# Two experts' rows as one tile of 128, with changed first stages and router order

## The chip, the cores and the metric

The kernel runs on one core of one Trainium2 chip. The metric is device time in microseconds (us): the median of the runs of one kernel. One further execution was profiled, and the rows below come from it.

## The reference

One layer of a streaming encoder on 512 tokens of 1024 features, all in float32:

```python
a = rmsnorm(h, g_mix)
z = a @ w_in            # gMLP u | gMLP v | c_q (384) | c_kv (256) | k_rope (64) | gate_a | gate_b
y_b = mla_branch(...)   # 8 heads: q = rmsnorm(c_q) @ w_uq; k, v = rmsnorm(c_kv) @ w_ukv; rotary part; softmax
y_a = gmlp_branch(...)  # 12 groups, a chunk-causal 128 x 128 matrix each
h = h + (sigmoid(gate_a) * y_a + sigmoid(gate_b) * y_b) @ w_out
m = rmsnorm(h, g_moe)
ids, wts = hierarchical_route(m, ...)   # best of 8 groups, then the best 2 of its 8 experts
h = h + moe_dispatch(m, ids, wts, w_e_gate, w_e_up, w_e_down)   # 64 SwiGLU experts, 1024 -> 256 -> 1024
h = h + sigmoid(rmsnorm(h, g_ple) @ w_ple_gate) * (p @ w_ple_proj)
out = rmsnorm(h, g_final)
```

512 tokens with two experts each are 1024 rows of work for 64 experts, 16 for one on average.

## The kernel before, in words

Every engine has a program of its own, written out by hand; semaphores order them. PE is the matrix engine, DVE the vector engine, ACT the scalar engine, POOL is GpSimd, and SP issues most DMAs. What an engine does next is fixed by the order of its program: an engine that waits holds up everything behind it.

A float32 product is made of three fast ones. ACT copies an operand to a rounded `hi` (`..._top` in the code), DVE forms the rest `lo = full - hi` (`..._rest`), and PE adds hi x hi, hi x lo and lo x hi (`product3`, L1653 to L1655).

**First stages.** ACT issues eight small DMAs (gains, rotary tables, biases, L664 to L671) before anything else. Then it takes the root of each of four row tiles `xs`, DVE scales them to `xn`, PE turns them (L1664), and ACT and DVE split them into `a_hi` and `a_lo`. PE computes five chunks of c_q and c_kv (`c_mm`) and the rotary key (`kr_mm`), each copied out by `c_out`. Then it turns the twelve spatial matrices `wsn` (L1691). After that come the heads' queries: two halves of `w_uq` (`uq_hi`), four products each, and two products each for the rotary part (`wpe`). These are followed by eight keys and eight values from `w_ukv` (`ukv_hi`), and by the scores of head 0. The second half of `w_uq` and both parts of `w_ukv` are split by ACT inside the loop that empties the queries' banks (`uq_top(1)` after the second bank, `ukv_hi` after the sixth and seventh), and DVE takes the rests between the rotary parts (`rope_parts`, `rope_rest`). `s_order`, `Q_BANKS` and the counts in the waits hold this order together.

**Middle.** Attention, the gates, gMLP, and the merged product `w_out`: weights come in units of 1 MB through three buffers.

**Router.** `second_gain(t)` adds the last product to `h` and scales it by the gain, PE turns it (`turn_second`), `m_top` and `m_rest` split it, and `route(t)` makes the logits. ACT also takes each row's root (`second_root`), scales the rows (`rows_scaled`), which SP writes to `m_rows` in HBM, and loads the table for the exponentials. DVE chooses experts and computes each row's rank in its expert. From these PE makes a table (`tab_mm`) that says, for each expert, which rows are in its 64 places. `tabs` holds the places in the result and `toks` the tokens, one column of 64 partitions for each expert; empty places hold a number out of bounds and move no row.

**Experts.** `expert_step` runs for 65 blocks: 64 experts and one block for an expert with over 64 rows. POOL copies the expert's column to `idx_x` (L595), gathers its rows from `m_rows` into `xg` (L601), 64 places, copies `idx_y` (L609) and scatters the result from `ysb` to `y_rows` (L614). PE turns the gathered rows with eight transposes into one bank (`turn_rows`, L1969). ACT and DVE split them into `xs2` (`rows_top` L940, `rows_rest` L1511), hi in columns 0 to 63 and rest in 64 to 127. `gate_up` is 16 matmuls (L1978, L1982), `fold_rows` adds the two column halves and turns them (L1990), `down` is 12 matmuls. Weights come through four buffers, 3 MB for an expert; SP issues a load when the block four back has been used:

```python
for u in range(NBUF):
    e = i * NBUF + u
    sp.wait_ge(gu_mm, e - (NBUF - 1))
    load_gate_up(e, u)
    sp.wait_ge(y_mm, e - (NBUF - 1))
    load_down(e, u)
```

Each step's weights take two `gate_up_top` on ACT (L927) and two `gate_up_rest` on DVE (L1498), one `down_top` (L950) and one `down_rest` (L1504). At the start, `extra_blocks` (16 small operations on DVE and one product) works out the 65th block.

Of the kernel before, what the change touches and what calls it, by code (L numbers as in the profile page):

```python
# [19 lines left out]
F32 = mybir.dt.float32  # L20
# [37 lines left out]
NBUF = 4  # L58
KB = 1024
# [6 lines left out]
def build(nc, x, p, g_mix, w_in, g_gv, w_spatial, b_spatial, w_gproj, g_cq, w_uq, g_ckv, w_ukv, w_mla_o, w_out,  # L66
          g_moe, w_router_g, b_router_g, w_router_e, b_router_e, w_e_gate, w_e_up, w_e_down, g_ple, w_ple_gate,
          w_ple_proj, g_final, cos_t, sin_t, out):
    with ExitStack() as ctx:
# [23 lines left out]
        wpe_hi = [at(f"wpe_hi{i}", (148, 144)[i], [P, 3, 4, ROPE], F32R) for i in range(2)]  # L93
        wc_hi = [at(f"wc_hi{c}", 104 + 4 * c, [P, ND, P], F32R) for c in range(5)]
        uq_hi = [at(f"uq_hi{i}", (138, 132)[i], [P, 3, 4, NOPE], F32R) for i in range(2)]
# [73 lines left out]
        at_rank = at("at_rank", 100.5, [P, 2, NT, CAP], F32R)  # L169
        number = at("number", 88, [P, 2, NT, NE], F32R)  # L170
        at_pos = at("at_pos", CONST + 12, [P, 2, NT, CAP], F32R)
        number_x = at("number_x", CONST + 14, [P, 2, NT, NX], F32R)
# [59 lines left out]
        tabs = small("tabs", [CAP, NE + NX], I32)  # L232
        toks = small("toks", [CAP, NE + NX], I32)
        idx_x = [small(f"idx_x{i}", [CAP, 1], I32) for i in range(2)]
        idx_y = [small(f"idx_y{i}", [CAP, 1], I32) for i in range(2)]
# [13 lines left out]
        bank = [ctx.enter_context(nc.psum_tensor(f"bank{i}", [P, S], F32)) for i in range(8)]  # L249
# [15 lines left out]
        W_KR, W_UQ, W_UKV = 6, 7, 11  # L265
# [131 lines left out]
        Q_BANKS = [5, 6, 7, 0, 5, 6, 7, 0, 5, 6, 7, 5]  # L397
# [125 lines left out]
        def _(pool):  # L523
# [62 lines left out]
            for b in range(2):  # L586
                pool.memset(xg[b][0:CAP], 0.0).then_inc(iota_ok, 1)
# [3 lines left out]
            def gather(e, u, i):  # L591

                b, n = u % 2, i * 2 + u // 2
# [7 lines left out]
                pool.indirect_dma_start(out=xg[b][0:CAP, :], out_offset=None, in_=m_dram[:, :],  # L601
                                        in_offset=bass.IndirectOffsetOnAxis(ap=idx_x[b][:], axis=0),
                                        bounds_check=last_row, oob_is_err=False).then_inc(xg_in[b], 16)

            def scatter(e, u, i):

                b, n = u % 2, i * 2 + u // 2
                past(pool, y_out[b], 16 * n)
                pool.tensor_copy(idx_y[b][:], tabs[:, bass.ds(e, 1)]).then_inc(iy_ok, 1)  # L609
                pool.wait_ge(iy_ok, e + 1)  # L610
                pool.wait_ge(y_sb, e + 1)
# [4 lines left out]
                                        in_=ysb[b][0:CAP, :], in_offset=None,  # L616
# [4 lines left out]
            for u in range(NBUF):  # L621
                gather(u, u, 0)
            with pool.Fori(1, NE // NBUF) as i:
                for u in range(NBUF):
                    gather(i * NBUF + u, u, i)
                    scatter((i - 1) * NBUF + u, u, i - 1)
            last = NE // NBUF - 1
            pool.wait_ge(toks_ok, 2)
            gather(NE, 0, last + 1)
            for u in range(NBUF):  # L630
                scatter(last * NBUF + u, u, last)
            scatter(NE, 0, last + 1)
            pool.wait_ge(y_out[0], 16 * (NE // 2 + EX))
            pool.wait_ge(y_out[1], 16 * NE // 2)
            pool.wait_ge(extra_ok, 1)
            extra_v = pool.value_load(extra_i[0:1, 0:1], min_val=0, max_val=NX)
            with pool.If(extra_v > EX):
                pool.sem_inc(block_free, 1)
                with pool.Fori(EX, NX - 1) as j:
                    n = j + NE  # L640
                    pool.tensor_copy(idx_x[0][:], toks[:, bass.ds(n, 1)]).then_inc(ix_ok, 1)
                    pool.tensor_copy(idx_y[0][:], tabs[:, bass.ds(n, 1)]).then_inc(iy_ok, 1)
                    pool.wait_ge(ix_ok, n + 1)
                    pool.wait_ge(iy_ok, n + 1)

                    pool.sem_inc(dma_go, 1)
                    pool.indirect_dma_start(out=xg[0][0:CAP, :], out_offset=None, in_=m_dram[:, :],
                                            in_offset=bass.IndirectOffsetOnAxis(ap=idx_x[0][:], axis=0),
                                            bounds_check=last_row, oob_is_err=False).then_inc(xg_in[0], 16)
                    pool.wait_ge(y_sb, n + 1)  # L650
# [4 lines left out]
                                            in_=ysb[0][0:CAP, :], in_offset=None,  # L655
                                            bounds_check=last_result, oob_is_err=False).then_inc(y_out[0], 16)
                    pool.wait_ge(y_out[0], j * 16 + 16 * (NE // 2 + 1))
# [4 lines left out]
        def _(act):  # L662
            with nc.allow_non_contiguous_dma(reason="gains, one per partition"):
                act.dma_start(gcq[:], g_cq[0].rearrange("(k p) -> p k", p=P)).then_inc(consts_in, 16)  # L664
                act.dma_start(gckv[:], g_ckv[0].rearrange("(k p) -> p k", p=P)).then_inc(consts_in, 16)
                act.dma_start(gvg[:], g_gv[0].rearrange("(k p) -> p k", p=P)).then_inc(consts_in, 16)
            act.dma_start(cosT[:], cos_t).then_inc(rope_in, 16)  # L667
            act.dma_start(sinT[:], sin_t).then_inc(rope_in, 16)
            act.dma_start(bsp[:], b_spatial[0:1].to_broadcast([P, NG, P])).then_inc(bias_in, 16)
            act.dma_start(bias[:, 0], b_router_g[0:1, :].to_broadcast([P, NGRP])).then_inc(bias_in, 16)  # L670
            act.dma_start(bias[:, 1:NGRP + 1], b_router_e[0:1].to_broadcast([P, NGRP, EPG])).then_inc(bias_in, 16)  # L671

            act.wait_ge(ident_ok, 1)

# [38 lines left out]
            def uq_top(half):  # L713

                arrived(act, PC_UQ + half)
                if half == 0:
                    act.wait_ge(x_mm, 2 * NT)
                else:

                    act.wait_ge(ws_mm, 3)  # L720
                act.activation(uq_hi[half][:], nope(piece(PC_UQ + half)), ACT.Copy).then_inc(w_top, 1)

            def wpe_top(half):
                act.wait_ge(wpe_ok, half + 1)

                if half:
                    act.wait_ge(kr_mm, 1)
# [33 lines left out]
            for b in range(3):  # L761
                act.wait_ge(ws_mm, b + 1)
                act.activation(wsT[:, 4 * b:4 * b + 4].rearrange("p g t -> p (g t)"), bank[1 + b][:], ACT.Copy)\
                    .then_inc(ws_sb, 1)
            for c in range(3, 5):
                c_top(c)
            wpe_top(0)
            rope_top(0)

            for a in range(16):  # L770
# [3 lines left out]
                if a == 1:  # L774
                    uq_top(1)
                if a == 2:
                    wpe_top(1)
                if a in (5, 6, 9, 10):
                    rope_top((5, 6, 9, 10).index(a) + 1)
                if a in (5, 6):  # L780
                    arrived(act, PC_UKV)
                    act.activation(ukv_hi[:, a - 5], piece(PC_UKV)[:, a - 5], ACT.Copy).then_inc(w_top, 1)
# [37 lines left out]
            softmax_exp(0)  # L820
            for hd in range(NH):
# [143 lines left out]
            def expert_step(i, u):  # L965
# [14 lines left out]
                if n != NS - 1:  # L980
                    rows_top(e + 1, nu % 2)
# [1130 lines left out]
```

## Time and profile before

| | us |
|---|---|
| median of 3 runs (lowest, highest) | 1243.83 (1242.47, 1245.26) |
| the profiled execution, its own time | 1243.48 |
| its span on the core | 1241.7 |
| outside the span | 1.78 |
| PE busy | 1167.4 (94%) |
| DVE busy | 855.3 (69%) |
| ACT busy | 760.0 (61%) |
| POOL busy | 470.6 (38%) |
| bytes moved by DMA | 279.34 MB, mean 225 GB/s |

The span runs from the first instruction to the last. Matmuls are pipelined, so PE's busy time includes time in which a matmul was only finishing. The first stages take 0 to about 139 us, the middle until 572, the router until 601, the experts until 1170, and the last stage until the end.

### The profile page before, as it was taken

What the parts mean: (1) busy time and instruction counts of PE and PEld (TensorE: products, weight loads), DVE (VectorE), ACT (ScalarE), POOL (GpSimd) and SP (SyncE); (2) the same over time, 40 slices, a digit from 0 to 9 for tenths busy, and PEclk for the clock granted to TensorE, in tenths of its full rate; (3) what the DMA queues carried; (4) which work ended last, traced back from release to release, by engine and by line L of the source; (5) the groups of instructions that cost most, each with busy time, mean ns of one, the idle gap of its engine ahead of it and who ended that gap; (6) DMA issues with size and microseconds to landing.
All of it is one profiled execution on the core that took longest, in us unless ns stands there. A gap on an engine that the chain in (4) does not pass through costs nothing.

```text
span 1241.7 us, 15691 instructions
## 1 busy us (share of the span) xinstructions
PE 1167.4 (94%) x5643; PEld 916.7 (74%) x5643; DVE 855.3 (69%) x976; ACT 760.0 (61%) x903; POOL 470.6 (38%) x307
## 2 busy tenths in 40 slices
PE   2978999999999999997499999999999999999997
PEld 1766768888888888887377777777777777777676
DVE  4487672233342523436899999999999999999784
ACT  4234474212332332225399999899998999998855
POOL 1002000000000401100368878877788788786100
PEclk8998999999999999999599999999999999999999
DMA  9100311333323224353589999999999999999531
GB/s 353 38 1 1 102 42 61 102 102 102 100 77 96 77 84 163 118 196 137 210 313 378 385 380 383 381 381 385 387 380 392 385 382 388 390 383 392 189 130 51
DMA packets 90168, 279.34 MB, mean 225 GB/s; under 512 B 17296, under 2 KB 51088, under 8 KB 64400
## 3 DMA queue, kind: packets, MB, share of 16 engines
q1 hardware_dynamic: 72480, 265.31, 56.1%
q0 software_dynamic: 10400, 8.42, 2.4%
q10 hardware_dynamic: 7248, 5.06, 1.3%
q8 instruction: 27, 0.44, 0.1%
q14 instruction: 13, 0.11, 0.0%
HBM read 283.19 MB, written 21.23 MB: 245 GB/s over the span
## 4 chain that ended last, share of the span: by engine, by line
PE 88%; DVE 6%; ACT 3%; issue 1%; ACTq 1%; DMA 1%; POOL 0%; POOLq 0%; SPq 0%; DVEq 0%
PE bank L1653 18%; PE bank L1655 18%; PE bank L1654 17%; PE bank L1978 10%; PE bank L1982 9%; PE bank L1969 5%; PE bank L1990 4%; PE bank L1747 1%; PE bank L1778 1%; PE bank L1871 1%; PE bank L1770 1%; ACTq L667 1%; PE bank L1647 0%; DVE piece_lo L1105 0%; PE bank L1749 0%
## 5 line engine op out<-in xcount | busy, mean ns | idle before, releaser
L1498 DVE TENSOR_TENSOR gu_lo<-gu,gu_hi 128x2048 fp32r<-128x2048 f32 x130 | 292.2, 2288 | 30.2 <-ACT gu_hi L927 30.1
L927 ACT ACTIVATE gu_hi<-gu 128x2048 fp32r<-128x2048 f32 x130 | 241.5, 1910 | 0.0
L1252 DVE TENSOR_TENSOR unit_lo<-unit_raw,unit_hi 128x2048 fp32r<-128x2048 f32 (+1 forms) x36 | 80.3, 2231 | 146.3 <-ACT unit_hi L817 146.3
L601 POOL DMA_INDIRECT xg<-m_rows,idx_x x65 | 132.8, 2043 | 67.0 <-PE bank L1969 63.6
L1504 DVE TENSOR_TENSOR dn_lo<-dn,dn_hi 128x2048 fp32r<-128x2048 f32 x65 | 148.2, 2281 | 1.1 <-ACT dn_hi L950 1.1
L817 ACT ACTIVATE unit_hi<-unit_raw 128x2048 fp32r<-128x2048 f32 (+1 forms) x36 | 65.5, 1820 | 127.7 <-PE bank L1655 127.7
L1978 PE MATMUL bank<-gu_hi,xs 128*128 128x512 f32 x520 | 137.5, 407 | 2.6 <-DVE xs L1511 2.6
L1982 PE MATMUL bank<-gu_lo,xs 128*128 128x512 f32 x520 | 129.1, 391 | 0.0
L609 POOL COPY idx_y<-tabs 64x1 int32 (+1 forms) x65 | 124.3, 1912 | 0.0
L950 ACT ACTIVATE dn_hi<-dn 128x2048 fp32r<-128x2048 f32 x65 | 124.2, 1910 | 0.0
L1982 PEld LDWEIGHTS bank<-gu_lo,xs 128*128 128x128 f32 x520 | 98.3, 189 | 20.6
L595 POOL COPY idx_x<-toks 64x1 int32 (+1 forms) x65 | 110.1, 1694 | 8.0 <-DVE toks L1454 7.9
L1978 PEld LDWEIGHTS bank<-gu_hi,xs 128*128 128x128 f32 x520 | 93.9, 191 | 20.3 <-DVE xs L1511 3.1
L1653 PE MATMUL bank<-dn_hi,hs 128*64 128x512 f32 x260 | 105.2, 404 | 1.5 <-DVE hs L1520 1.5
L1655 PE MATMUL bank<-dn_hi,hs 128*64 128x512 f32 x260 | 102.2, 393 | 0.0
L1654 PE MATMUL bank<-dn_lo,hs 128*64 128x512 f32 x260 | 101.9, 392 | 0.0
L574 POOL TENSOR_TENSOR uT<-uT,tmp 128x512 f32<-128x512 f32 x12 | 15.4, 1333 | 222.2 <-DVE tmp L1302 222.2
L962 ACT ACTIVATE ysb<-bank 64x512 f32<-64x512 f32 x130 | 69.8, 586 | 38.8 <-PE bank L1655 38.8
L614 POOL DMA_INDIRECT y_rows<-ysb,idx_y x65 | 60.8, 935 | 76.3 <-POOL idx_y L609 50.8
L1653 PE MATMUL bank<-a_hi,unit_hi 128*128 128x512 f32 x224 | 87.3, 390 | 0.0
L1655 PE MATMUL bank<-a_hi,unit_lo 128*128 128x512 f32 x224 | 87.2, 389 | 0.0
L1654 PE MATMUL bank<-a_lo,unit_hi 128*128 128x512 f32 x224 | 87.1, 389 | 0.0
(335 smaller groups left out, 2308.7 us busy)
## 6 DMA issues: line engine op xcount, KB each, us to landing
gu<-in_w_e_gate_dram SPq DMA_DIRECT2D x65, 1024.0 KB, 8.9
gu<-in_w_e_up_dram SPq DMA_DIRECT2D x65, 1024.0 KB, 14.1
dn<-in_w_e_down_dram SPq DMA_DIRECT2D x65, 1024.0 KB, 10.0
unit_raw<-in_w_in_dram SPq DMA_DIRECT2D x20, 1024.0 KB, 5.1
unit_raw<-in_w_gproj_dram SPq DMA_DIRECT2D x8, 768.0 KB, 4.3
unit_raw<-in_w_mla_o_dram SPq DMA_DIRECT2D x4, 1024.0 KB, 4.7
unit_raw<-in_w_out_dram SPq DMA_DIRECT2D x4, 1024.0 KB, 4.9
wpg<-in_w_ple_gate_dram SPq DMA_DIRECT2D x4, 1024.0 KB, 14.2
```

What stands on the lines that cost most here:

```text
L595: pool.tensor_copy(idx_x[b][:], toks[:, bass.ds(e, 1)]).then_inc(ix_ok, 1)
L601: pool.indirect_dma_start(out=xg[b][0:CAP, :], out_offset=None, in_=m_dram[:, :], in_offset=bass.IndirectOffsetOnAxis(ap=idx_x[b][:], axis=0),
L609: pool.tensor_copy(idx_y[b][:], tabs[:, bass.ds(e, 1)]).then_inc(iy_ok, 1)
L927: act.activation(gu_hi[b][:, :, c].rearrange("p r k n -> p r (k n)"), gu[u][:, :, c].rearrange("p r k n -> p r (k n)"), ACT.Copy).then_inc ...
L950: act.activation(dn_hi[u % 2][:], dn[u][:], ACT.Copy).then_inc(dn_top, 1)
L1498: dve.tensor_tensor(*(m[:, :, c].rearrange("p r k n -> p r (k n)") for m in (gu_lo[u], gu[u])), gu_hi[u % 2][:, :, c].rearrange("p r k n - ...
L1504: dve.tensor_tensor(dn_lo[u][:], dn[u][:], dn_hi[u % 2][:].bitcast(F32), ALU.subtract).then_inc(dn_rest, 1)
L1653: pe.matmul(dst, a_top, b_top, start=(start and n == 0), stop=False)
L1654: pe.matmul(dst, a_top, b_rest, start=False, stop=False)
L1655: ins = pe.matmul(dst, a_rest, b_top, start=False, stop=(stop and n == len(quads) - 1))
L1978: pe.matmul(bank[1 + b][:], xs2[b][:, k], gu_hi[b][:, :, k], start=(k == 0), stop=False)
L1982: ins = pe.matmul(bank[1 + b][:], xs2[b][:, k], gu_lo[u][:, :, k], start=False, stop=(k == ND - 1))
```

## The change

Experts. The rows of two experts (a pair, q) are gathered by one indirect DMA into 128 partitions of `xg`, 64 each, and scattered by one. `tabs` and `toks` have 128 partitions and 32 columns. PE turns a pair with eight transposes of 128 x 128 into `rows_bank`, two PSUM banks side by side, in the odd steps; `rows_top` and `rows_rest` take one expert's half of it in each step, with the same number of elements as before. The first four gathers read their column of `toks` directly, without a copy. `extra_blocks` runs before the first `gate_up_rest` and not after it. Matmuls of gate, up and down, the splits of their weights, and the loads from HBM and their order stay.

First stages. ACT loads the table of the root before the rows come, and issues the small DMAs later, in three groups. `uq_top(1)` and both `wpe_top` stand between the squares of the c chunks, `ukv_top` around the roots; DVE's rests follow. The spatial matrices are turned between the first queries. All eight keys come before the scores of head 0, and all eight values after them. `head_scores` waits for the rotary parts of its own head alone.

Router. On ACT `second_root(2)` moves ahead of `m_top(0)`, and `rows_scaled(0)` to `(3)` stand behind `second_root(3)`. On DVE the constants `iota8` and `second_gain(3)` move ahead of `m_rest(0)`. `at_rank` has 128 columns a row and not 64.

The diff, cut to its core:

```diff
+NP = NE // 2
-        at_rank = at("at_rank", 100.5, [P, 2, NT, CAP], F32R)
+        at_rank = at("at_rank", 90, [P, 2, NT, 2 * CAP], F32R)
-        tabs = small("tabs", [CAP, NE + NX], I32)
-        toks = small("toks", [CAP, NE + NX], I32)
+        tabs = small("tabs", [P, NP + NX], I32)
+        toks = small("toks", [P, NP + NX], I32)
+        rows_bank = ctx.enter_context(nc.psum_tensor("rows_bank", [P, 2 * S], F32))
...
+            def gather(q, b, n):
                 past(pool, xg_in[b], 16 * n)
-                pool.tensor_copy(idx_x[b][:], toks[:, bass.ds(e, 1)]).then_inc(ix_ok, 1)
-                pool.wait_ge(ix_ok, e + 1)
-                past(pool, xt_mm, e - 1)
+                if isinstance(q, int) and q < 4:
+                    rows = toks[:, q:q + 1]
+                else:
+                    rows = idx_x[b][:]
+                    pool.tensor_copy(rows, toks[:, bass.ds(q, 1)]).then_inc(ix_ok, 1)
+                    pool.wait_ge(ix_ok, q - 3)
+                past(pool, xt_mm, q - 1)
                 pool.sem_inc(dma_go, 1)
-                pool.indirect_dma_start(out=xg[b][0:CAP, :], out_offset=None, in_=m_dram[:, :],
+                pool.indirect_dma_start(out=xg[b][:], out_offset=None, in_=m_dram[:, :],
...
+            with pool.Fori(2, NP // 2) as i:
+                gather(i * 2, 0, i)
+                scatter(i * 2 - 3, 1, i - 2)
+                gather(i * 2 + 1, 1, i)
+                scatter(i * 2 - 2, 0, i - 1)
...
         def _(act):
-            with nc.allow_non_contiguous_dma(reason="gains, one per partition"):
-                act.dma_start(gcq[:], g_cq[0].rearrange("(k p) -> p k", p=P)).then_inc(consts_in, 16)
...
             act.wait_ge(ident_ok, 1)
+            act.activation(rstd[:, 2 * NT:2 * NT + 1], eps[:], ACT.Sqrt)
...
-            for c in range(4):
-                c_square(c)
+            gains_in()
+            c_square(0)
+            wpe_top(0)
+            uq_top(1)
+            c_square(1)
+            wpe_top(1)
+            rope_tables_in()
+            c_square(2)
+            biases_in()
+            c_square(3)
             c_root(0)
+            ukv_top(0)
             c_square(4)
             for c in range(3):
                 c_top(c)
+            ukv_top(1)
             c_root(1)
...
             second_root(0)
             second_root(1)
-            m_top(0)
-            m_top(1)
             second_root(2)
+            for t in range(NT):
+                m_top(t)
+            second_root(3)
             rows_scaled(0)
             rows_scaled(1)
-            m_top(2)
-            m_top(3)
-            second_root(3)
             rows_scaled(2)
             rows_scaled(3)
...
-            for c in range(4):
-                c_out(c)
+            c_out(0)
+            wpe_rest(0)
+            c_out(1)
+            uq_rest(1)
+            c_out(2)
+            wpe_rest(1)
+            c_out(3)
...
+            rope_parts(0, 7).then_inc(kr_mul, 1)
+            for k in range(2):
+                ukv_rest(k)
+            pe_parts(0)
+            rope_rest(0)
...
             second_gain(2)
+            link(dve.memset(iota8[:, 0:1], 0.0))
...
+            second_gain(3)
             m_rest(0)
             m_rest(1)
+            m_rest(2)
             second_inverse(2)
-            second_gain(3)
-            m_rest(2)
             m_rest(3)
...
+            extra_blocks()
             gate_up_rest(0, 0, 0)
-            extra_blocks()
...
+                    if half == 0 and j < 3:
+                        turn_spatial(j)
...
-            def turn_rows(e, b, fills):
+            def turn_rows(b, fills, read):
                 for k in range(ND):
-                    ins = pe.transpose(bank[0][:, CAP * k:CAP * (k + 1)], xg[b][0:CAP, k:D:ND],
-                                       ident[0:CAP, 0:CAP])
+                    ins = pe.transpose(rows_bank[:, P * k:P * (k + 1)], xg[b][:, k:D:ND], ident[:])
...
-                if n != NS - 1:
-                    turn_rows(e + 1, nu % 2, 16 * (ni * 2 + nu // 2 + 1))
+                if u % 2:
+                    turn_rows(nu // 2, 16 * (ni + 1), e + 1)
```

## Rows read from the trace of the kernel before

**Rows 1.** Windows: busy (instructions) of PE, PEld, DVE, ACT, POOL; clock, DMA share, GB/s

```profile
586.00:602.00 16.00, 2.39 (x13) 2.12 (x13) 14.01 (x32) 7.64 (x5) 2.61 (x3) 0.50 1.00 417
640.00:850.00 210.00, 210.00 (x1088) 158.39 (x1086) 197.20 (x172) 190.44 (x197) 167.61 (x100) 1.00 0.98 384
850.00:1130.00 280.00, 280.00 (x1446) 211.38 (x1446) 262.33 (x231) 255.05 (x264) 223.29 (x132) 1.00 1.00 386
```

**Rows 2.** Timeline: one turn in the router, two in the experts; start, duration

```profile
578.81 1.16 PE L1912 MATMUL bank<-ident,hn 128*128 128x128 f32 x8 [0.50 <-DVE hn L1339]
...
802.86 1.09 PE L1969 MATMUL bank<-ident,xg 64*128 64x64 f32 x8
...
811.38 1.09 PE L1969 MATMUL bank<-ident,xg 64*128 64x64 f32 x8
```

**Rows 3.** Groups by shape, 700 to 1100 us (47 blocks): busy, mean ns, idle before

```profile
L1498 DVE TENSOR_TENSOR gu_lo<-gu,gu_hi 128x2048 fp32r<-128x2048 f32 x95 | 213.6, 2288 | 24.0 <-ACT gu_hi L927 24.0
L601 POOL DMA_INDIRECT xg<-m_rows,idx_x x47 | 99.6, 2119 | 41.1 <-PE bank L1969 41.1
```

**Rows 4.** Landing of `gu`, issued 640 to 700 us, then 1050 to 1100 us

```profile
DMA to landing us min/median/max: 7.8/9.9/14.0
...
DMA to landing us min/median/max: 8.6/12.7/16.8
```

**Rows 5.** PE's waits from 30 to 130 us: in total, times, longest

```profile
PE bank L1653 <- DVE piece_lo L1105: 10.2, 2, 5.2
PE bank L1653 <- issue: 1.8, 1, 1.8
```

**Rows 6.** Chain that ended last, from 88 us: one matmul before, one after the clock rises

```profile
95.20 0.43 PE bank L1653
...
96.41 0.23 PE bank L1653
```

**Rows 7.** Timeline of the first 32 us

```profile
1.23 0.43 SPq L423 DMA_DIRECT2D gmxb<-in_g_mix_dram  x1
1.70 1.57 SPq L421 DMA_DIRECT2D xs<-in_x_dram  x3
3.31 4.62 SPq L425 DMA_DIRECT2D piece<-in_w_in_dram  x2
...
16.64 1.28 DVE L1148 SCALAR_TENSOR_TENSOR xn<-xs,rstd,gmxb 128x1024 f32<-128x1024 f32 x1
...
31.75 0.80 PE L1653 MATMUL bank<-a_hi,wc_hi 128*128 128x512 f32 x1 [1.56 <-DVE a_lo L1111]
```

**Rows 8.** From DMA issue to landing: `gmxb`, `xs` (four), `piece` (five), `gvg`, in this order

```profile
DMA to landing us min/median/max: 6.5/6.5/6.5
...
DMA to landing us min/median/max: 3.7/7.9/9.0
...
DMA to landing us min/median/max: 14.0/17.6/19.2
...
DMA to landing us min/median/max: 15.7/15.7/15.7
```

**Rows 9.** Timeline of the router

```profile
575.83 2.17 ACT L909 ACTIVATE hn<-hn,rstd 128x1024 f32<-128x1024 f32 x2
...
587.10 0.44 ACT L931 ACTIVATE prob<-prob 128x288 f32<-128x288 f32 x1 [1.50 <-DVE prob L1404]
...
598.60 0.69 DVE L1442 TENSOR_TENSOR at_rank<-iota_r,r_of 128x512 fp32r<-128x512 f32 x1
```

**Rows 10.** Timeline of the first expert blocks

```profile
601.22 2.12 POOL L595 COPY idx_x<-toks 64x1 int32<-64x1 int32 x1 [7.92 <-DVE toks L1454]
...
605.41 0.42 POOL L595 COPY idx_x<-toks 64x1 int32<-64x1 int32 x1
...
609.83 0.80 PE L1978 MATMUL bank<-gu_hi,xs 128*128 128x512 f32 x1 [1.41 <-DVE xs L1511]
...
616.50 1.09 PE L1969 MATMUL bank<-ident,xg 64*128 64x64 f32 x8
```

More of the change, by code:

```diff
@@ L58 @@
 NBUF = 4
+NP = NE // 2
+NPX = NP + EX
 KB = 1024
@@ L773, in _ @@
                 act.activation(dst, bank[1 + a % 4][:], ACT.Copy).then_inc(qkA_sb, 1)
-                if a == 1:
-                    uq_top(1)
+                if a < 3:
+                    spatial_out(a)
                 if a == 2:
[L777 to L782, printed above, removed]
+                    for c in range(3, 5):
+                        c_top(c)
+                if a in (5, 8, 11, 13):
+                    rope_top((5, 8, 11, 13).index(a))
             def softmax_exp(hd):
@@ L961, in result_out @@
                 for half in range(2):
[L962 removed]
+                    ins = act.activation(ysb[b][CAP * h:CAP * (h + 1), 512 * half:512 * (half + 1)],
+                                         bank[6 + half][0:CAP, :], ACT.Copy)
                 ins.then_inc(y_sb, 1)
@@ L1194, in _, with ukv_rest, pe_parts @@
                 c_rest(c)
-            wpe_rest(0)
-            dve.wait_ge(rope_in, 32)
-            dve.wait_ge(kr_mm, 1)
-            rope_parts(0, 7).then_inc(kr_mul, 1)
-            dve.wait_ge(ws_sb, 3)
-            dve.memset(wsT[CHUNK:P, :, 0:CHUNK], 0.0).then_inc(ws_zero, 1)
-            uq_rest(1)
-            wpe_rest(1)
-            rope_rest(0)
+            def ukv_rest(k):
+                weight_rest(W_UKV + k, rest_of(PC_UKV)[:, k], piece(PC_UKV)[:, k], ukv_hi[:, k])
+            def pe_parts(d):
+                dve.wait_ge(qkD_mm, d + 1)
+                rope_parts(d + 1, Q_BANKS[d]).then_inc(qkD_sb, 1)
             def value_out(n):
@@ L1211, in value_out @@
                     .then_inc(qkD_sb, 1)
-            for d in range(4):
-                dve.wait_ge(qkD_mm, d + 1)
-                rope_parts(d + 1, Q_BANKS[d]).then_inc(qkD_sb, 1)
-                if d in (1, 2):
-                    weight_rest(W_UKV + d - 1, rest_of(PC_UKV)[:, d - 1], piece(PC_UKV)[:, d - 1], ukv_hi[:, d - 1])
-                if d:
-                    rope_rest(d)
-            value_out(0)
-            rope_rest(4)
-            for n in range(1, 4):
-                value_out(n)
+            dve.wait_ge(rope_in, 32)
+            dve.wait_ge(kr_mm, 1)
+            rope_parts(0, 7).then_inc(kr_mul, 1)
[3 more added lines that the diff above has]
+            rope_rest(0)
+            pe_parts(1)
+            rope_rest(1)
+            pe_parts(2)
+            rope_rest(2)
+            pe_parts(3)
             def maxima(hd):
@@ L1260, in _ @@
             maxima(0)
+            value_out(0)
+            value_out(1)
+            rope_rest(3)
+            value_out(2)
+            value_out(3)
+            rope_rest(4)
             for n in range(4, 8):
@@ L1977, in gate_up @@
                 for k in range(ND):
-                    pe.matmul(bank[1 + b][:], xs2[b][:, k], gu_hi[b][:, :, k], start=(k == 0), stop=False)
+                    pe.matmul(bank[GB[b]][:], xs2[b][:, k], gu_hi[b][:, :, k], start=(k == 0), stop=False)
                 for k in range(ND):
```

235 lines of the change are left out of this document (123 added, 112 removed).

## The prediction

> **What bounds the kernel now.** I read the stages first, by windows over the span, then in each stage the view that shows its limit. In the experts PE is busy without a break at full clock, and DVE for 94% and ACT for 91% of the same time [rows 1]. The turns of two successive blocks stand 8.52 us apart [rows 2], and they stand so all through the stage, so PE sets the pace. But it is not alone. A block needs 3 MB of weights, 3.146 MB in decimal, and 16 rows of 4 KB in and out on average, 0.131 MB: 3.277 MB, which every 8.52 us is 385 GB/s. The DMA engines are busy 98% of the time from 640 to 850 and 100% from 850 to 1130, at 384 and 386 GB/s [rows 1]. And the queue in front of them grows: the slowest weight load takes 14.0 us to land early in the stage and 16.8 late [rows 4]. ACT wants a block's gate and up about two blocks after their issue, 17.04 us. So the stage began with 3 us to spare and ends with 0.2. The reader is to see here two limits at the same height: taking work off PE alone can't give much.
>
> DVE waits 24.0 us in 47 blocks for ACT's `gu_hi` [rows 3], 0.51 us a block, so its own floor is 8.52 - 0.51 = 8.01 us.
>
> In the first stages it is different. The DMAs are idle there after 36 us, and PE waits for splits that ACT and DVE do late: 10.2 us in two waits for weight rests, and 1.8 us before the first query [rows 5]. After each long wait the granted clock is at the lower level, a matmul's step is 0.43 us and not 0.23 [rows 6], for 12 matmuls after the first wait and 13 after the second. Before that, PE's first product starts at 31.75 us, though DVE's chain towards it starts only at 16.64 [rows 7]: ACT issues eight DMAs before it takes the first root. The middle, 139 to 572 us, is PE without a gap and nothing in it changes, so what the first stages gain is carried through.
>
> **The change, part by part.** The sum is made against the profiled execution, 1243.48 us (span 1241.7 and 1.78 around it), 0.35 us under the median of the runs.
>
> *Start, -8.0.* With the root's table loaded early and the DMAs out of ACT's way, the first `xn` waits for its row tile, 3.7 us after issue [rows 8], and for `gmxb`: issued at 1.23 [rows 7], landing 6.5 later [rows 8], 7.7 us. That is 8.9 us before 16.64. The other row tiles are issued by 3.27 and take at most 9.0, so the last is there by 12.3, where its turn at the new pace comes at about 14; the second comes a little late, which I put at 0.9. The first piece of w_in, issued at 3.31 and 14.0 on its way, is there at 17.3 and is needed at about 18. So -8.0. Ends: -10 if the row tiles come sooner without the small DMAs beside them, -4 if tiles and piece hold the chain.
>
> *Gains issued late, +1.* DVE waits for the three gain vectors ahead of `c_out(0)`. They are now issued after `uq_top(0)`, at about 28 us in the new time, into a queue that the pieces fill until about 34. The slowest took 15.7 us [rows 8]. Behind this wait stand, in turn, `c_out(0)`, `wpe_rest(0)`, `c_out(1)`, `uq_rest(1)`, `c_out(2)`, about 7 us, and PE needs the square of the third chunk at about 47. If the gains land by 40 it costs nothing, and if they take 15.7 us again, 44 + 7 - 47 = 4. I take 1.
>
> *First stages, -17.* The splits of w_uq's second half and w_ukv now stand in time in which ACT and DVE waited for PE's chunks. The two waits of 10.2 go. With them goes the slow clock: 25 matmuls at 0.20 us more, and the first of each stretch, 5.4. The 1.8 before the first query goes too, since the spatial turns stand between the queries. Together 17.4. What is late next: the keys need DVE's `ukv_rest(1)`, behind `rope_parts(0)` at about 89 in old time, where PE comes to them at 96.5; and the scores of head 0 need `rope_rest(1)`, ready about 101, where PE comes at 107. Both are covered. I take 0.4 off for the banks that values and last keys share. Ends: -10 if one of the two splits is still late, -17.4.
>
> *Router, +2.* `rows_scaled` for four tiles now stands in one piece behind the last root, 4 x 1.08 [rows 9], where two of them lay in a gap of ACT. That makes the table load and the exponential 2.1 us later on ACT's side; before, ACT waited 1.50 for DVE there [rows 9]. DVE gains nothing from its constants moved ahead, for it then waits for the exponential: +0.6. `at_rank` is 1024 columns and not 512, +0.69 by its row [rows 9], and `tabs` in two parts +0.2. SP waits for `hn_ok` ahead of the second block's load, so about 10 MB are issued 6 us later and are still moving when the first gather comes: +0.5. Sum +2.0; ends 0 and +5.
>
> *Start of the experts, -1.* The first gather loses its copy of 2.12 us [rows 10]. That gives nothing: PE's first expert product starts at 609.83 when DVE has done `gate_up_rest`, `extra_blocks` and `rows_rest`, and these three have the same sum in the new order. The second block's turn at 616.50, 1.09 us [rows 10], falls away: -1.0. The new gather has 128 places and half of the fixed cost for each block; before its turn it has two blocks' time.
>
> *Expert blocks, -4.* PE turns a pair in eight transposes. Eight transposes of 128 x 128 took 1.16 us with their tail, eight of 64 rows 1.09 [rows 2], so one turn in two goes, 0.5 us a block, and PE would run at 8.0. DVE's floor is 8.01. ACT, DVE and PE do the rest of their work unchanged. What remains is the DMA: where it is already busy all the time nothing is gained, 0 of 280 us from 850 to 1130, and from 640 to 850 the idle 2%, 4.2 us [rows 1]. At the start of the stage the queue is empty and blocks may run at 8.0 until the 3 us of slack are used, but that only brings the same bytes forward. Ends: 0 if the 98% were no idle time, -9 if the transfers ran at 384 / 0.98 = 392 GB/s all through, 490 us x (1 - 384.6 / 392).
>
> *End, 0.* The last scatter and the last stage stay.
>
> Sum: -8.0 + 1 - 17 + 2 - 1 - 4 = -27. 1243.5 - 27 = 1216.5.
>
> **Rivals.** *The DMA isn't the bound.* From 586 to 602 us, with many loads in the queue, the same kind of load ran at 417 GB/s [rows 1]; at that rate a block's bytes take 7.86 us, and DVE's 8.01 decides. 60 blocks x 0.51 = 31 in place of 4: 1190. Against it: the landing times grow, which they could not at a demand of 385 if 417 were to be had beside the gathers, scatters and new issues. The Trainium skill, in "DMA: Bandwidth & Descriptors", section "Bandwidth", gives 425 GB/s for a 16 MB read on a core alone; by that a block would take an estimated 7.7 us and this rival would hold. The same section has about 358 GB/s as the share of one core at the HBM, by which a block could not be under an estimated 9.2 us; the 8.52 us here rule that out. The trace lies between the two.
>
> *The gains or the pieces are late,* as above: +4 for the gains or +4 for the start, 1221, and 1225 with both.
>
> *Only the first stages count and the router costs more.* If the gather waits behind the late loads as long as weight loads do, up to 5 us, and the stage gives 0: 1223.
>
> *Slower.* POOL becomes the bound of the experts. It is busy 167.61 of 210 us [rows 1], 6.8 a block, 13.6 a pair. The commands are halved in number, so at equal price a pair takes 6.8, at double price for double rows 13.6, both under 17.04. A gather took 2.119 us [rows 3]. It decides from commands 2.5 times as dear; each further us costs 32 us over the stage, and 0.85 us beyond it makes up the 27 and the kernel is slower. At three times the price a pair would take 20.4: (20.4 - 17.04) x 32 = 107, less the 23 from outside the blocks, 1327. For it speaks that a copy of 64 numbers took 2.12 us beside a long DVE instruction and 0.42 beside short ones [rows 10], so POOL's prices are not its own. The Trainium skill's page "SBUF — State Buffer", section "SBUF: two separate sides", says that such a DVE instruction locks GpSimd out for as long as it lasts; by that, an indirect DMA would wait for an instruction and not pay for rows, which is why this case is put low.
>
> **How the numbers follow.** Chances: the forecast with its own ends (1208 to 1221) 0.62; late gains, pieces or gather (1221 to 1230) 0.20; the DMA not the bound (1188 to 1200) 0.13; slower 0.03; a change that does nothing 0.02, spread around before. Predicted 1216.5. The range 1203 to 1228 leaves out the 0.13, the 0.03 and the edges. A measurement of this kernel can tell about 0.2%, 2.5 us, from no change. Faster 0.95, same 0.02, slower 0.03.
>
> **What would show it.** Right: the first product at about 24 us; no wait of PE over 2 us between 60 and 120; the first turn of head 0 at about 118 and not 142.5; between first logits and first gather 1 to 2 us more than before; turns of pairs about 16.9 us apart, DMA share 1.00 from the start of the stage, and waits of ACT for `gu` that were not there. Wrong: turns 16.1 us apart with landing times that stay; PE's ones product late behind `c_out`; gathers that land after PE asks for them.

## The result and the profile after

The changed kernel takes 1200.79 us, median of 4 runs (1199.16 to 1204.42), against 1244.03 of the kernel before (1242.47 to 1245.26, 4 runs on the same chip). The ratio is 0.9657, 95% interval 0.9632 to 0.9682: 43 us faster. The forecast was 27 us faster, with 1203 to 1228 as the range. The profiled execution took 1201.27 us, its span is 1198.4.

Milestones cut the difference of the spans, 1241.7 - 1198.4 = 43.3, into four parts; the last column has the terms of the prediction that belong to each:

| at | before | after | moved | this part | forecast |
|---|---|---|---|---|---|
| first product | 31.75 | 21.25 | -10.5 | -10.5 | -8 |
| first turn of the router (end of the middle) | 571.87 | 544.28 | -27.6 | -17.1 | +1 - 17 |
| second block's gate-up product | 619.01 | 595.71 | -23.3 | +4.3 | +2 - 1 |
| end of the span | 1241.7 | 1198.4 | -43.3 | -20.0 | -4 |

One term is far off: the expert blocks. The first stages come from this timeline, in the columns of [rows 7]; `xn` stood at 16.64 before, and the first product at 31.75:

```profile
6.53 1.28 DVE L1168 SCALAR_TENSOR_TENSOR xn<-xs,rstd,gmxb 128x1024 f32<-128x1024 f32 x1 [0.23 <-DMA gmxb<-in_g_mix_dram]
...
21.25 0.80 PE L1690 MATMUL rows_bank<-a_hi,wc_hi 128*128 128x512 f32 x1 [1.56 <-DVE a_lo L1131]
```

The first `xn` waits for `gmxb` as expected, but that lands 1.2 us sooner. The waits of PE in [rows 5] are gone: from 30 to 130 us it waits for no other engine. The granted clock over the first 139 us is 1.00, where it was 0.91. Head 0 is turned at 114.76 where it was 142.55.

The windows of the changed kernel in the experts, in the columns of [rows 1]:

```profile
640.00:850.00 210.00, 205.27 (x1039) 157.57 (x1039) 206.00 (x181) 200.84 (x208) 100.51 (x52) 1.00 1.00 404
850.00:1090.00 240.00, 228.20 (x1151) 174.77 (x1151) 229.64 (x202) 224.05 (x232) 99.64 (x56) 1.00 0.99 394
```

The DMA engines had been busy for 98 to 100% of the time at 384 to 386 GB/s [rows 1]. Now they are busy for 99 to 100% of it and move 404 and 394. The turns of pairs on PE's timeline (start, duration), early and late, answer to [rows 2]:

```profile
617.01 1.04 PE L2011 MATMUL rows_bank<-ident,xg 128*128 128x128 f32 x8
632.93 1.04 PE L2011 MATMUL rows_bank<-ident,xg 128*128 128x128 f32 x8
...
793.16 1.04 PE L2011 MATMUL rows_bank<-ident,xg 128*128 128x128 f32 x8
...
1093.20 1.04 PE L2011 MATMUL rows_bank<-ident,xg 128*128 128x128 f32 x8
```

The pairs stand 15.92 us apart at first, 7.96 a block, and (793.16 - 617.01) / 11 = 16.01 up to 793. From there on they stand (1093.20 - 793.16) / 18 = 16.67 apart. Over the stage that is 0.31 us a block less than the 8.52 of before, about 19 us for some 60 blocks. Two limits follow each other. These groups by shape from 700 to 1090 answer to [rows 3], and the waits from 640 to 1100 (in total, times, longest) show the second limit:

```profile
L1534 DVE TENSOR_TENSOR gu_lo<-gu,gu_hi 128x2048 fp32r<-128x2048 f32 x95 | 213.4, 2288 | 12.2 <-ACT gu_hi L946 11.5
L946 ACT ACTIVATE gu_hi<-gu 128x2048 fp32r<-128x2048 f32 x94 | 174.9, 1909 | 17.7 <-DMA gu<-in_w_e_up_dram 16.9
L609 POOL DMA_INDIRECT xg<-m_rows,idx_x x24 | 54.3, 2263 | 32.9 <-PE rows_bank L2011 19.5 <-POOL idx_x L603 13.4
```

```profile
ACT gu_hi L946 <- DMA gu<-in_w_e_up_dram: 16.9, 31, 1.3
```

Until about 780 us DVE and PE have next to no slack (118.89 and 118.72 busy of the 120 us from 650 to 770); later ACT waits for the up weights, nearly all of the 31 times. A gather of 128 places costs POOL 2.26 us where one of 64 cost 2.12 [rows 3], and there are half as many. With the scatters at 1.74 us and not 0.92, POOL is busy 100.51 us of the 210 and not 167.61 [rows 1]. The landing of `gu` issued from 640 to 700, from 900 to 1000 and from 1050 to 1100, to be set beside [rows 4]:

```profile
DMA to landing us min/median/max: 9.1/11.7/14.6
...
DMA to landing us min/median/max: 8.6/13.6/18.7
...
DMA to landing us min/median/max: 8.9/12.8/17.9
```

In the router, PE's and ACT's timeline:

```profile
544.28 1.94 PE L1954 MATMUL bank<-ident,hn 128*128 128x128 f32 x16
546.06 1.06 PE L1954 MATMUL rows_bank<-ident,hn 128*128 128x128 f32 x8
548.14 0.31 PE L1964 MATMUL bank<-wrs,m_hi 128*128 128x144 f32 x1 [1.02 <-DVE m_lo L1380]
...
551.34 0.47 PE L1964 MATMUL bank<-wrs,m_hi 128*128 128x144 f32 x1
...
552.62 1.97 PE L1954 MATMUL bank<-ident,hn 128*128 128x128 f32 x8
...
563.52 0.44 ACT L950 ACTIVATE prob<-prob 128x288 f32<-128x288 f32 x1 [1.26 <-DVE prob L1434]
...
576.30 1.92 PE L1684 MATMUL bank<-number,at_rank 128*128 128x64 f32 x8 [2.76 <-DVE at_rank L1472]
...
584.97 1.94 PE L2011 MATMUL rows_bank<-ident,xg 128*128 128x128 f32 x8 [6.75 <-DMA xg<-m_rows,toks]
```

PE waits 1.02 us for a left-over ahead of the router's products, and from 550.6 on it is at the lower clock: 0.47 and not 0.31 us for a product, 1.97 for the turn of the last tile that took 1.16 [rows 2]. From the first turn to the exponential it is 19.2 us where it was 15.2.

### The profile page after: what moved, and what is told of

It reads as the page before. It is cut to its first block, busy times and chain, and to the rows that moved or that the text cites. A ratio compares the mean times of both kernels' runs of the same rounds, so it can differ in the third digit from the quotient of the medians.

```text
span 1198.4 us, 14824 instructions
## 1 busy us (share of the span) xinstructions
PE 1130.0 (94%) x5387; PEld 896.4 (75%) x5387; DVE 854.5 (71%) x978; ACT 760.8 (63%) x903; POOL 276.3 (23%) x175
## 4 chain that ended last, share of the span: by engine, by line
PE 67%; DMA 17%; DVE 8%; ACT 4%; issue 3%; SPq 1%; POOLq 0%; DVEq 0%; ACTq 0%
DMA gu<-in_w_e_up_dram 14%; PE bank L1692 13%; PE bank L1690 13%; PE bank L1691 13%; PE bank L2019 5%; PE bank L2023 4%; DVE gu_lo L1534 4%; PE rows_bank L1690 3%; PE rows_bank L1691 3%; PE rows_bank L1692 3%; ACT gu_hi L946 2%; PE rows_bank L2011 2%; PE bank L1821 1%; PE rows_bank L1795 1%; PE bank L2031 1%
## 5 line engine op out<-in xcount | busy, mean ns | idle before, releaser
L1534 DVE TENSOR_TENSOR gu_lo<-gu,gu_hi 128x2048 fp32r<-128x2048 f32 x130 | 291.9, 2287 | 12.6 <-ACT gu_hi L946 11.7
L621 POOL DMA_INDIRECT y_rows<-ysb,idx_y x33 | 56.7, 1719 | 260.6 <-ACT ysb L981 260.6
L2031 PEld LDWEIGHTS bank<-fold,gs 128*128 128x128 f32 x520 | 71.4, 197 | 8.8 <-ACT gs L964 0.4
L609 POOL DMA_INDIRECT xg<-m_rows,idx_x x29 | 65.5, 2257 | 37.1 <-PE rows_bank L2011 19.5
L1690 PE MATMUL bank<-a_hi,unit_hi 128*128 128x512 f32 x176 | 68.6, 390 | 0.0
L1691 PE MATMUL bank<-a_lo,unit_hi 128*128 128x512 f32 x176 | 68.5, 389 | 0.0
L1692 PE MATMUL bank<-a_hi,unit_lo 128*128 128x512 f32 x176 | 68.5, 389 | 0.0
L2031 PE MATMUL bank<-fold,gs 128*128 128x64 f32 x520 | 68.0, 274 | 0.3 <-ACT gs L964 0.3
L579 POOL TENSOR_TENSOR uT<-uT,tmp 128x512 f32<-128x512 f32 x12 | 15.4, 1333 | 222.2 <-DVE tmp L1333 222.2
```

Of the source, the lines that this page charges most:

```text
L1534: dve.tensor_tensor(*(m[:, :, c].rearrange("p r k n -> p r (k n)") for m in (gu_lo[u], gu[u])), gu_hi[u % 2][:, :, c].rearrange("p r k n - ...
L1690: pe.matmul(dst, a_top, b_top, start=(start and n == 0), stop=False)
L1691: pe.matmul(dst, a_top, b_rest, start=False, stop=False)
L1692: ins = pe.matmul(dst, a_rest, b_top, start=False, stop=(stop and n == len(quads) - 1))
L2031: ins = pe.matmul(bank[3 + b][:, CAP * m:CAP * (m + 1)], gs[b][:, c:FE * (m // 2 + 1):2], fold[:], start=True, stop=True)
```

## The experiments

Two theories of the expert stage. **A:** the 385 GB/s of the kernel before was only what its pace asked for, and the pace was TensorE's alone. **B:** 130 small indirect DMAs (65 gathers, 65 scatters) held the capacity at 385, and 66 in their place raised it. All ratios are to the kernel before on the same chip.

**TensorE's relief alone.** In the kernel before:

```diff
-                for k in range(ND):
+                for k in range(ND // 2):
                     ins = pe.transpose(bank[0][:, CAP * k:CAP * (k + 1)], xg[b][0:CAP, k:D:ND],
```

> The kernel before, but the turn of a block's rows does only four of its eight transposes (half of the row features are left unturned, so the products use old data). All 130 row DMAs stay at 64 rows. The turn took 1.03 to 1.09 us, so TensorE loses about 0.52 us a block and its own work falls from 8.52 to about 8.0 us, the size it has in the changed kernel. Theory A (the 385 GB/s of the kernel before was only what TensorE's pace asked for): the blocks fall to 8.0 to 8.3 us as in the changed kernel, 60 x 0.2 to 0.5 us = 12 to 30 us gained, near 1243.8 - 20 = 1224, and the stage moves 393 GB/s or more. Theory B (130 small row DMAs held the capacity at 385 GB/s, fewer of them raised it): blocks stay at 8.45 or more, at most 4 us gained, 1240, and the gate-up loads land later and later with the scalar engine waiting for them.

Measured 1252.43 us, ratio 1.0065 (1.0048 to 1.0082): slower than before. Both theories missed. The first blocks ran as A says, 8.09 us apart at 393 GB/s (640 to 700 us), with all 130 small DMAs in place. Then the rows came late. PE's turns, then the waits from 650 to 1090:

```profile
672.76 0.66 PE L1969 MATMUL bank<-ident,xg 64*128 64x64 f32 x4
...
681.96 0.62 PE L1969 MATMUL bank<-ident,xg 64*128 64x64 f32 x4 [1.04 <-DMA xg<-m_rows,idx_x]
```

```profile
ACT ysb L962 <- DMA y_rows<-ysb,idx_y: 24.3, 22, 2.2
...
PE bank L1969 <- DMA xg<-m_rows,idx_x: 18.9, 12, 3.0
```

and POOL has no free moment between its instructions:

```profile
671.44 2.24 POOL L595 COPY idx_x<-toks 64x1 int32 x1
674.49 2.18 POOL L601 DMA_INDIRECT xg<-m_rows,idx_x  x1 [0.81 <-POOL idx_x L595]
676.67 2.01 POOL L609 COPY idx_y<-tabs 64x1 int32 x1
679.52 0.92 POOL L614 DMA_INDIRECT y_rows<-ysb,idx_y  x1 [0.85 <-POOL idx_y L609]
680.45 1.87 POOL L595 COPY idx_x<-toks 64x1 int32 x1
```

A block costs POOL two copies, two issues and two waits of 0.8 us for its own copy to be seen, 8.5 to 9 us. Why it became slower than the kernel before shows in POOL's scatters over the whole execution, before and here (group by line: busy, mean ns, idle before):

```profile
L614 POOL DMA_INDIRECT y_rows<-ysb,idx_y x65 | 60.8, 935 | 76.3 <-POOL idx_y L609 50.8
...
L614 POOL DMA_INDIRECT y_rows<-ysb,idx_y x65 | 118.3, 1820 | 70.5 <-POOL idx_y L609 48.2
```

The same scatter of 64 places took twice as long (from 650 to 1090 us 1.86 and not 0.92). There the four instructions of a block, copies included, came to 7.06 us on average and not 6.80, with the two waits to 8.7, and from 640 us to the end of the experts the turns stood 8.69 us apart. A third theory, **C:** with TensorE at 8.0 us, POOL's chain is the bound, and the pairs free both at once.

**POOL relieved as well, then POOL alone.** The kernel before_half_turns, with

```diff
-                pool.tensor_copy(idx_x[b][:], toks[:, bass.ds(e, 1)]).then_inc(ix_ok, 1)
-                pool.wait_ge(ix_ok, e + 1)
+                pool.sem_inc(ix_ok, 1)
...
-                                        in_offset=bass.IndirectOffsetOnAxis(ap=idx_x[b][:], axis=0),
+                                        in_offset=bass.IndirectOffsetOnAxis(ap=toks[:, 1:2], axis=0),
```

and the same edit with all eight transposes.

> The kernel before with four of eight transposes a block, as in before_half_turns (1252 us, the rows landing after TensorE asked for them), and now without GpSimd's copy of the gather's index: each gather takes a fixed column of indices (the rows of one expert every time). The copy and the wait behind it are 2.0 + 0.8 us of the 8.5 us that GpSimd spent on a block there. If GpSimd's own chain is what made that kernel slower, the blocks now come 8.09 us apart, as its first ones did: 60 x (8.52 - 8.09) = 26 us below the kernel before, 1218 to 1222. If it is the time that a small row DMA takes to land (7.0 to 7.9 us), it stays at 1245 to 1252.

> The kernel before with all eight transposes, and only GpSimd's copy of the gather's index taken out (fixed column, rows of one expert). If TensorE alone set the 8.52 us of the kernel before, GpSimd's relief is worth nothing by itself: 1243 (the first gather 2 us earlier at most: 1241). If GpSimd's chain was already costing time in it, blocks below 8.5 us and 1235.

With half the transposes it took 1226.86 us, 0.9863 (0.9848 to 0.9878), 25.6 us below before_half_turns, so C holds. The edit takes away the copy and also gathers the rows of one expert every time, which are fewer: the small DMAs moved 5.63 MB from 650 to 1090 us and 6.97 in the kernel before. That this alone brought the rows in earlier is not borne out: in full_no_copy, with the same fewer rows, a gather landed in 7.8 us at the median, as in the kernel before. With all eight transposes it took 1243.36, 0.9993 (0.9984 to 1.0002): nothing. TensorE and POOL both stood at 8.5 us a block in the kernel before, and relief of one alone was worth nothing, or less. PE's turns of half_no_copy, early and late, ten and nine blocks apart, then its windows:

```profile
656.91 0.65 PE L1967 MATMUL bank<-ident,xg 64*128 64x64 f32 x4
...
737.77 0.65 PE L1967 MATMUL bank<-ident,xg 64*128 64x64 f32 x4
...
984.55 0.65 PE L1967 MATMUL bank<-ident,xg 64*128 64x64 f32 x4
...
1059.11 0.66 PE L1967 MATMUL bank<-ident,xg 64*128 64x64 f32 x4
```

```profile
650.00:770.00 120.00, 120.00 (x595) 89.02 (x593) 118.47 (x105) 113.11 (x119) 96.54 (x46) 1.00 1.01 395
900.00:1090.00 190.00, 187.39 (x913) 137.77 (x912) 182.12 (x158) 174.27 (x184) 117.67 (x69) 1.00 0.99 391
```

8.09 us a block and, late, 8.28. The 5 to 9 us by which it missed its expectation are these late blocks: ACT waits 28 times, 18.1 us, for the up weights. With all 130 small DMAs, if fewer bytes in them, the memory gave 395 and 391 GB/s. So 385 was no ceiling, against B; but neither was the pace TensorE's alone, as A had it.

**TensorE's old time in the changed kernel.** Each pair turned twice:

```diff
-                for k in range(ND):
+                for k in list(range(ND)) * 2:
                     ins = pe.transpose(rows_bank[:, P * k:P * (k + 1)], xg[b][:, k:D:ND], ident[:])
```

> The changed kernel with each pair's eight transposes done twice: TensorE has 0.9 us more a pair (0.44 a block), 15.93 + 0.9 = 16.8 us a pair, with half the row DMAs. If TensorE is the bound of the first 11 pairs (16.01 apart) and the DMA of the last 19 (16.63 apart), the first lose 0.8 us each and the last about 0.2: 9 + 4 = 13 us, 1214, the scalar engine's waits for gate-up loads (16.9 us before) fall to near 2 us, and the loads land in 8 to 14 us as in the kernel before. If the DMA were the bound all through, it would cost nothing: 1201.

Measured 1217.97 us, 0.9789 (0.9773 to 0.9805), 17 above the changed kernel where 13 were expected. Its windows:

```profile
650.00:770.00 120.00, 118.71 (x626) 92.57 (x625) 113.44 (x103) 110.32 (x114) 40.96 (x29) 1.00 0.98 385
900.00:1090.00 190.00, 188.01 (x990) 146.60 (x989) 180.04 (x158) 174.86 (x181) 62.76 (x45) 1.00 0.99 391
```

Pairs stand 16.87 us apart all through and ACT's waits for weights are gone. With TensorE slow again, halving the row DMAs is worth 17.04 - 16.87 = 0.17 us a pair at most. It does show in the landing: from 650 to 1090 up weights land in 11.1 us at the median, where in the kernel before, at nearly this pace, it was 14.2.

**No gathers.** The changed kernel, each gather replaced by an increment of its semaphore; the experts then compute on rows of zeros.

```diff
-                pool.indirect_dma_start(out=xg[b][:], out_offset=None, in_=m_dram[:, :],
...
+                pool.sem_inc(xg_in[b], 16)
```

> The changed kernel without its 33 gathers of rows (the rows stay zero; the scatters stay). Every theory gives the 5 us between the index and the first turn. Theory A (capacity near 395 GB/s whatever the row DMAs do): the late blocks, 16.63 us a pair at 394 to 398 GB/s, lose only the gathered bytes, 1 to 2 per cent, 3 to 5 us: in all 8 to 10 us, 1192. Theory B (each row DMA holds the others up): pairs fall to the 15.93 us of TensorE all through, 19 x 0.7 = 13 us more than A's smaller part: in all 17 to 19 us, 1183.

Measured 1188.21 us, 0.9552 (0.9536 to 0.9568), between the two. The first turn came 5.6 us earlier, but the first product only 0.8, since it then waited 6.21 us for DVE. The pairs kept 15.97 us to the end ((1095.95 - 616.96) / 30); the windows of this kernel:

```profile
650.00:770.00 120.00, 118.70 (x601) 90.84 (x600) 118.96 (x106) 116.30 (x121) 40.91 (x23) 1.00 1.00 402
900.00:1090.00 190.00, 188.24 (x954) 144.45 (x954) 188.59 (x168) 184.43 (x193) 65.48 (x35) 1.00 1.00 402
```

402 GB/s was the demand here, and up weights still landed in 11 us. The late 394 of the changed kernel is thus a limit that the gathers take part in, and not by their bytes alone: those are 2% (0.94 of 48.9 MB from 650 to 770), which makes the demand at this pace 410. A piece of B is right: with the gathers the stream stopped at 394, without them it carried 402.

**The parts.** Three runs: the changed kernel with the first stages of the kernel before (pairs_and_router_only); the kernel before with the new start only (start_only); the changed kernel with the old order of the eight small DMAs (issues_first). The core of the second edit, in which the eight issues that stood ahead of these lines go:

```diff
             act.wait_ge(ident_ok, 1)
+            act.activation(rstd[:, 2 * NT:2 * NT + 1], eps[:], ACT.Sqrt)
...
-            for c in range(4):
-                c_square(c)
+            gains_in()
+            c_square(0)
+            c_square(1)
+            rope_tables_in()
+            c_square(2)
+            biases_in()
+            c_square(3)
```

> The expert pairs and the router's changes alone, on the first stages of the kernel before. The trace after says that the stretch up to the last turn in the second stage gave 27.6 us, so this should gain 43 - 27.6 = 15.5 us: 1228. By the terms of the prediction (+2, -1, -4) it would gain 3 us: 1241.

> The kernel before with the start alone changed (first square, then the gains; tables and biases between the later squares). The first product of the second half of the stage should move by 8 to 10.5 us. If all of it stays: 1234. If the waits that follow in the kernel before (10.2 us of TensorE between 60 and 120) take part of the gain or shrink with it: 1230 to 1238.

> The changed kernel with the scalar engine's eight DMA issues again ahead of its first split (the order of the kernel before), all else of the first stages changed. If the start's gain (first product 31.75 to 21.25, 10.5 us) stays to the end, this is slower by 10 to 11 us: 1211. If the order changes behind it hide a late start, by less: 1205.

| run | us | ratio (interval) |
|---|---|---|
| pairs_and_router_only | 1228.48 | 0.9888 (0.9854 to 0.9922) |
| start_only | 1234.75 | 0.9919 (0.9904 to 0.9934) |
| issues_first | 1207.84 | 0.9713 (0.9695 to 0.9731) |

So the pairs and the router gave 15.4 us, the first stages the other 27.7 (1228.48 - 1200.79); of these the start gave 8.9 alone and 7.1 on top of the rest, and the new order behind it 19 to 21. The interval of pairs_and_router_only leaves about 4 us either way to the first two figures. Issues_first came out between its two expectations, 1205 and 1211: it keeps the early square root, and its first product was at 29.94, not 31.75.

**The router.** The left-overs of tiles 0 and 1 go ahead of the last gain:

```diff
             link(dve.tensor_scalar(iota8up[:], iota8[:], float(EPG), None, ALU.add))
+            m_rest(0)
+            m_rest(1)
             second_gain(3)
             link(dve.tensor_scalar(sel[:, NT], ones[:, 0:NE], 0.0, None, ALU.mult))
-            m_rest(0)
-            m_rest(1)
             m_rest(2)
```

> The changed kernel with the vector engine taking the left-overs m_lo of tiles 0 and 1 ahead of the last gain (as the kernel before did), so that TensorE does not wait 1.02 us ahead of the router's products. If that wait is what brought TensorE's clock to the lower level at 550.6 (the products then took 0.47 instead of 0.31 us), the exponential comes 1 us + 3 us earlier: 1197, or somewhat more if the row DMA behind it gives part back. If the fall of the clock has another cause, the gain is 1 us at most: 1200.

Measured 1197.07 us, 0.9618 (0.9604 to 0.9631), 3.7 us below the changed kernel, as expected. Of the kernels here that leave no work out none is faster; three more orders (below) are level with it. Its turn of the last tile starts at 551.63 and takes 1.16 us, the exponential comes 15.1 us after the first turn, as in the kernel before:

```profile
545.30 1.94 PE L1954 MATMUL bank<-ident,hn 128*128 128x128 f32 x16
547.07 1.06 PE L1954 MATMUL rows_bank<-ident,hn 128*128 128x128 f32 x8
551.63 1.16 PE L1954 MATMUL bank<-ident,hn 128*128 128x128 f32 x8
```

But wait and clock do not go together strictly. Five profiles have the wait of 1.0 us: in three (the changed kernel, after_no_gathers, issues_first) the clock fell in the products, in after_double_turns and pairs_and_router_only it held. And in both_back (below), which has no wait of over 0.57 us there, it fell as well, 2.5 us behind that wait:

```profile
553.08 0.33 PE L1966 MATMUL bank<-wrs,m_hi 128*128 128x144 f32 x1 [0.57 <-DVE m_lo L1382]
...
555.85 0.47 PE L1966 MATMUL bank<-wrs,m_hi 128*128 128x144 f32 x1
```

So the wait of 1.0 us is neither needed for the fall nor enough for it. That left_over_first gains by keeping the clock is likely, and the cause of the fall is not shown.

Three more orders on top of it, ACT's old order, DVE's old order of `extra_blocks`, and both:

> left_over_first with, in addition, the scalar engine's order of the kernel before in the router (the scaled rows of tiles 0 and 1 between the high parts of tiles 1 and 2). In left_over_first the exponential began 1.7 us after its input was there, straight behind four scaled rows and a table load on the scalar engine, so taking two of them earlier should bring it up to 1.7 us forward: 1195.5. The prediction had priced this move at 0.6 us. If the first gather, whose rows come from these scaled rows, or the DMA of the experts sets the rest, nothing is left: 1197.

> left_over_first with the extra blocks' index work behind the first gate-up split again on the vector engine. The vector engine has both done before the first rows arrive in either order (it waited 1.6 us for them), so nothing changes: 1197. If the split's big subtraction holds up GpSimd's gather issue beside it, as the 2.12 us of the index copy in the kernel before suggests, 1 to 2 us slower: 1198.5.

> Both of the above on left_over_first. The sum of the two if they are independent: between 1195.5 and 1197.

```diff
+            m_top(0)
+            m_top(1)
             second_root(2)
-            for t in range(NT):
-                m_top(t)
-            second_root(3)
             rows_scaled(0)
             rows_scaled(1)
+            m_top(2)
+            m_top(3)
+            second_root(3)
             rows_scaled(2)
```

```diff
-            extra_blocks()
             gate_up_rest(0, 0, 0)
+            extra_blocks()
```

The first two edits stand above, each on top of left_over_first; both_back has both. They took 1196.96, 1197.57 and 1197.83 us, ratios 0.9626 (0.9613 to 0.9639), 0.9619 (0.9603 to 0.9634) and 0.9625 (0.961 to 0.9639): no difference from left_over_first. ACT's order did bring the exponential 0.8 us forward (14.3 us after the first turn), but the end did not move. With `extra_blocks` behind, the first gather's issue took 2.24 us beside the long subtraction and not 1.22, and the first product came no later for it.

## Why the prediction missed: the expert blocks

**Start and gains, right in kind.** -8 became -10.5 at the first product and -7 to -9 at the end. The gains, put at +1, cost 0.4 at most: `gvg` landed 5.0 us after its issue, not 15.7 [rows 8], DVE waited 2.0 us for it, and the product of squares behind it came 10.1 us earlier than before, where the first product had come 10.5 earlier.

**First stages, right.** -17 forecast, -17.1 measured, and by the mechanism named: both waits of [rows 5] gone.

**Router and start of the experts, mis-sized.** +1 forecast for the two, +4.3 measured at the second block. `at_rank` was priced by its row and took 1.23 for 0.69, but its product was left out, 1.92 for 1.06, and DVE's gain ahead of two left-overs was not followed to its waiter, PE: 1.02 us, and in this profile about 3 more at the lower clock. This made the kernel 3 us slower than forecast and the next step made it 16 us faster, so the total shows less of that miss than there is. The move of the scaled rows, priced at 0.6, is worth nothing that could be measured.

**Expert blocks, the step that failed: "What remains is the DMA: where it is already busy all the time nothing is gained".** The term was -4 and is -20. Half the turns take away 0.5 us of TensorE as worked out, and DVE's floor was 7.96 for the 8.01 read from [rows 3]; the failure is that a busy share of 1.00 and growing landing times were taken for a ceiling. The same engines, as busy, moved 395 GB/s in half_no_copy with every small DMA in place, and 402 to 407 in the changed kernel and without gathers. The share counts time in which a packet was under way, and said nothing of how much more fits. The growing landing times were no sign of a ceiling at 385 either, since up weights landed sooner at 402 GB/s without gathers (11 us) than at 385 before (14.2). But there was little to spare: the changed kernel ran into waits for weights from about 780 us. Had the late pairs kept 15.92 us, the 18 of them would have given 18 x 0.75 = 13 us more, about what after_no_gathers got (12.6).

**The rival that was nearest,** "the DMA isn't the bound" (1190, chance 0.13), was right in its mechanism for the first third and not for the rest; 1200.8 lies between it and the forecast, 2 us outside the range. The 417 GB/s of the burst in [rows 1] was the row that told, and was set aside for the landing times. The Trainium skill, "DMA: Bandwidth & Descriptors", section "Bandwidth", has 425 GB/s for a 16 MB read on a core alone. The traces agree in so far as they stay below it, at most 408 GB/s over 100 us of the experts (700 to 800 in the changed kernel).

**POOL.** The prediction looked only at whether POOL would become the bound after the change, and read 6.8 us a block from its busy time. With the two waits of 0.8 us for its own copies it was 8.5, the same as TensorE. It escaped notice because its cost went with the change. Had the change only shortened the turns, the same working would have forecast a gain and the kernel would have been slower, as before_half_turns was. The copy of 64 numbers took 1.9 to 2.2 us beside DVE's long subtractions, as in [rows 10]. The Trainium skill, "SBUF — State Buffer", section "SBUF: two separate sides", says that a DVE instruction with two inputs in SBUF, as these subtractions are, locks out a GpSimd operation that reads SBUF for as long as it lasts, and these rows agree.

**Open:** why the same engines gave 407 GB/s from 650 to 770 and 394 from 900 to 1090 in one kernel; and what decides whether TensorE's clock falls after a wait of 0.6 to 1 us.

## What to carry to other kernels

A DMA share of 1.00 is no ceiling. Look for a stretch in the same trace where the same loads run with a full queue, take that rate as the upper end (417 in the burst here, 394 to 407 held), and take only a consumer's wait for the load as proof of a limit. When one engine paces a loop, add up for each other engine the whole chain of a block with the semaphore waits between its own instructions, not its busy time: here POOL stood at 8.5 us behind TensorE's 8.5, and relief of either alone was worth nothing or less, of both 17 to 20 us. When an instruction is moved ahead of others on its engine, follow each of those to its waiter.

## What had not been expected of the hardware

A gather costs its issuing engine nearly the same for 128 places as for 64: 2.26 and 2.12 us in the middle of the experts, 0.99 and 0.97 at their start. What stands beside it matters more than the number of places: a scatter of 64 took 0.92 us in the kernel before, 1.86 in before_half_turns and 1.91 in half_no_copy, one of 128 took 1.74. A copy that GpSimd waits for by a semaphore before its next DMA costs 0.8 us behind its end. The landing of gathered rows does not follow the number of places either: at the median 9.2 us for 128 places in the changed kernel, 6.6 in after_double_turns, and 7.8 for 64 in the kernel before. TensorE kept its full clock in two profiles and lost it in three after the same wait of 1.0 us, and lost it in one more after a wait of 0.57.
